# The branch for crowded experts in front of the last turn, the last down load in column quarters, the final gain multiplied before the scaling

### What does this kernel compute?

```python
h = h + mlstm_mixer(rmsnorm(h), ...)              # layer 0: 256 tokens, D = 1024
h = h + hier_moe(rmsnorm(h), ...)                 # 32 experts, hidden size 256, 2 per token
h = h + nsa_mixer(rmsnorm(h), ...)                # layer 1, attention
h = h + hier_moe(rmsnorm(h), ...)
return rmsnorm(h, final_norm)

def hier_moe(h, ...):                             # gate: two weights per token, 0 for the other experts
    def per_seq(args):
        xs, gs = args
        a = jnp.einsum('sd,edf->sef', xs, w_gate)
        u = jnp.einsum('sd,edf->sef', xs, w_up)
        hid = jax.nn.silu(a) * u * gs[..., None]
        return jnp.einsum('sef,efd->sd', hid, w_down)
```

### What was edited?

It does three things. The branch for crowded experts stands between the loop and the last turn on SP, ACT, DVE and PE, and has buffers of its own, so that the loads of the last turn can be in the ring beside it. The last down load (the second half of the columns) is issued as two of 256 columns, in rows of 1 KB; PE multiplies, ACT evicts and PE combines each by itself, the last into PSUM bank 4. At the end DVE multiplies h with the final gain for each half of the columns as soon as that half is added, and the scaling with rstd follows, tile 0 on DVE and tile 1 on ACT.

```diff
@@ SP, loads of a turn
-                                sp.dma_start(down_columns(n), src).then_inc(load_in[n % RING], 16)
+                                if m == 4:
+                                    sp.dma_start(down_columns(n), src).then_inc(load_in[n % RING], 16)
+                                else:
+                                    for c, landed in ((0, load_in[n % RING]), (1, quarter_in)):
+                                        cols = slice(c * QC, (c + 1) * QC)
+                                        sp.dma_start(down_columns(n)[:, :, :, cols], src[:, :, :, cols]).then_inc(landed, 16)
@@ SP; the same move on ACT, DVE and PE
-                turn(TURNS - 1, last=True)
                 sp.wait_ge(table_ready, layer + 1)
                 n_top = sp.value_load(table[0:1, T_COUNT:T_COUNT + 1], min_val=0, max_val=S)
                 q = extra[layer]
                 with sp.If(n_top > WIN):
...
                     sp.wait_ge(q["down"], MAX_EXTRA)
+                turn(TURNS - 1, last=True)
@@ SP, stores
-                sp.wait_ge(dve_final, t + 1)
+                sp.wait_ge(*((act_step, 4) if t else (dve_final, 3)))
                 sp.dma_start(out[0, t * P:(t + 1) * P, :], res[:, t, :]).then_inc(out_done, 16)
@@ ACT, last group
+                        if last and j == TURN - 1:
+                            act.wait_ge(half_done, p0 + QUADS)
+                            act.wait_ge(comb_done, p0 + QUADS - 2)
+                            act.activation(Y[:, j % 2, 512:512 + QC], bank[6][:, 0:QC], ACT.Copy).then_inc(y_a, 1)
+                            act.wait_ge(*down_used(layer, i, j, first))
+                            act.activation(Y[:, j % 2, 512 + QC:1024], bank[4][:, 0:QC], ACT.Copy).then_inc(y_a, 1)
+                            break
@@ ACT, end
             squares(4, junk[1])
+            act.wait_ge(rstd_ready, 5)
+            act.wait_ge(dve_final, 2)
+            act.activation(res[:, 1, :], res[:, 1, :], ACT.Copy, scale=rstd[:, 1:2]).then_inc(act_step, 1)
@@ DVE, behind each half's additions to h
+                    if layer:
+                        weigh_out(b)
+
+            def weigh_out(b):
+                dve.wait_ge(gfin_in, 16)
+                cols = slice(b * LC, (b + 1) * LC)
+                if b == 0:
+                    dve.wait_ge(h_ready, 14)
+                else:
+                    mean_square(4)
+                    dve.wait_ge(h_ready, 16)
+                for t in range(T):
+                    ins = dve.tensor_tensor(by_k(res[:, t, cols]), h_cols(t, b), by_k(gfin[:, cols]), ALU.mult)
+                ins.then_inc(dve_final, 1)
@@ DVE, end
-            mean_square(4)
             dve.wait_ge(rstd_ready, 5)
-            dve.wait_ge(gfin_in, 16)
-            for t in range(T):
-                dve.scalar_tensor_tensor(by_k(res[:, t, :]), h[:, t, :, :], rstd[:, t:t + 1], by_k(gfin), ALU.mult, ALU.mult).then_inc(dve_final, 1)
+            dve.wait_ge(dve_final, 2)
+            dve.tensor_scalar(res[:, 0, :], res[:, 0, :], rstd[:, 0:1], None, ALU.mult).then_inc(dve_final, 1)
@@ PE, last group
-                            for b in range(2):
+                            for b, at, width, y_bank in ((0, 0, LC, 5), (1, LC, QC, 6), (1, LC + QC, QC, 4)):
                                 n = moe_load(layer, j, 4 + b, first)
-                                arrived(pe, n, i)
+                                if y_bank == 4:
+                                    pe.wait_ge(quarter_in, 16 * (layer + 1))
+                                else:
+                                    arrived(pe, n, i)
+                                cols = slice(at - b * LC, at - b * LC + width)
                                 for f in range(FT):
                                     for r in range(GROUP):
-                                        ins = mm(bank[5 + b][r * WIN:(r + 1) * WIN, :], hidT[:, f, r * WIN:(r + 1) * WIN],
-                                                 down_columns(n)[:, r, f, :], start=(f == 0), stop=(f == FT - 1))
+                                        ins = mm(bank[y_bank][r * WIN:(r + 1) * WIN, 0:width], hidT[:, f, r * WIN:(r + 1) * WIN],
+                                                 down_columns(n)[:, r, f, cols], start=(f == 0), stop=(f == FT - 1))
...
-                                combine_last(b)
+                                combine_last(at, width)
```

More of the change, by code:

```diff
@@ L63 @@
 LC = 512
+QC = 256
 LOAD = KT * LC
@@ L304, in build @@
         ex_row = sb("ex_row", [P, WIN])
+        x_up = [cut(2048 * i, 2048 * (i + 1), ("p (k f) -> p k f", {"k": KT})) for i in range(2)]
+        x_down = cut(4096, 6144, ("p (f d) -> p f d", {"f": FT}))
+        x_win = cut(6144, 6400, ("p (k n) -> p k n", {"k": KT}))
+        x_sel = cut(6400, 6464, ("p (t n) -> p t n", {"t": T}))
+        x_GT, x_Y = cut(6464, 6720), cut(6720, 7744)
         ex7 = [cut(512 * i, 512 * i + MAX_EXTRA * NE, ("p (x e) -> p x e", {"e": NE})) for i in range(3)]
@@ L312, in build @@
         used = sem("used")
-        half_done = sem("half_done")
+        half_done, quarter_in = sem("half_done"), sem("quarter_in")
         comb_half = sem("comb_half")
@@ L494, in load_moe @@
             def load_moe(layer):
-                base = L_MOE[layer]
                 def downs(e, n):
@@ L563, in load_moe @@
                 with sp.If(n_top > WIN):
-                    sp.wait_ge(used, 2 * (base + LOADS * QUADS - N_SPARE))
+                    sp.wait_ge(spare_used, 4 * (layer + 1))
+                    sp.wait_ge(spare2_used, 4 * (layer + 1))
                     sp.wait_ge(q["table"], 1)
@@ L569, in again @@
                         for m, w in enumerate((moe_w_gate, moe_w_up)):
-                            sp.dma_start(ring[:, m, 0:LOAD // 2], w[layer, ds(e, 1)].rearrange("o (p k) f -> p (o k f)", k=KT)).then_inc(q["w"], 16)
-                        sp.dma_start(pair_down(2)[:, 0, :, :], moe_w_down[layer, ds(e, 1)].rearrange("o (f p) d -> p (o f) d", p=P)).then_inc(q["w"], 16)
+                            sp.dma_start(area[:, 2048 * m:2048 * (m + 1)], w[layer, ds(e, 1)].rearrange("o (p k) f -> p (o k f)", k=KT)).then_inc(q["w"], 16)
+                        sp.dma_start(x_down, moe_w_down[layer, ds(e, 1)].rearrange("o (f p) d -> p (o f) d", p=P)).then_inc(q["w"], 16)
                     again(0)
@@ L1152, in moe, with select @@
                 p0 = QUADS * layer
-                def select(row, b, n, inc, count):
+                def select(row, dst, n, inc, count):
                     for t in range(T):
-                        for m, dst in ((0, Sel[:, b, t, 0:n]), (1, Sel2[:, t, 0:n])):
-                            inc(dve.tensor_scalar(dst, row, vals[:, m, t:t + 1], rstd[:, t:t + 1], ALU.is_equal, ALU.mult))
+                        for m, out_of in ((0, dst), (1, Sel2)):
+                            inc(dve.tensor_scalar(out_of[:, t, 0:n], row, vals[:, m, t:t + 1], rstd[:, t:t + 1], ALU.is_equal, ALU.mult))
                     count()
-                    return dve.tensor_tensor(Sel[:, b, :, 0:n], Sel[:, b, :, 0:n], Sel2[:, :, 0:n], ALU.add)
+                    return dve.tensor_tensor(dst[:, :, 0:n], dst[:, :, 0:n], Sel2[:, :, 0:n], ALU.add)
                 def window(i, j):
@@ L1170, in moe @@
                 steps[0] += 2 * T
-                select(slots[:, 0:P], 0, P, lambda ins: ins.then_inc(dve_step, 1),
+                select(slots[:, 0:P], Sel[:, 0, :, :], P, lambda ins: ins.then_inc(dve_step, 1),
                        lambda: dve.wait_ge(dve_step, steps[0])).then_inc(sel_ready, 1)
@@ L1213, in turn @@
                             row = slots[:, ds((i * TURN + j + 1) * P, P)]
-                            select(row, (j + 1) % 2, P, inc, count).then_inc(sel_ready, 1)
+                            select(row, Sel[:, (j + 1) % 2, :, :], P, inc, count).then_inc(sel_ready, 1)
                             window(i, j + 1)
@@ L1226, in turn @@
                         if ahead:
-                            dve.wait_ge(half_done, p0 - layer + j + 1 + TURN * i)
+                            dve.wait_ge(half_done, p0 + j + 1 + TURN * i)
                         else:
@@ L1255, in xstep @@
                     dve.wait_ge(q["step"], n[0])
+                dve.wait_ge(spare_used, 4 * (layer + 1))
                 bc = lambda v: v.rearrange("p (o e) -> p o e", o=1).to_broadcast([P, MAX_EXTRA, NE])
@@ L1298, in again @@
                     count()
-                    select(ex_row[:, :], 0, WIN, inc, count).then_inc(q["sel"], 1)
+                    select(ex_row[:, :], x_sel, WIN, inc, count).then_inc(q["sel"], 1)
                     dve.wait_ge(q["gather"], j + 1)
@@ L1302, in again @@
                         ks = slice(b * KT // 2, (b + 1) * KT // 2)
-                        dve.tensor_tensor(xwin[:, 0, ks, 0:WIN], bank[5 + b][:, 0:KT // 2 * WIN].rearrange("p (k n) -> p k n", k=KT // 2),
```

(51 more changed lines are left out.)

### What did one profiled run look like?

The page is one execution under the profiler, slowest core; times in us unless marked ns, Lnnn a source line. Parts: engine busy times, 40 slices in busy tenths (PEclk is TensorE's granted clock), DMA queues, the critical chain, the costliest instruction groups (busy, mean ns, idle before and its releaser), DMA issues.

```text
span 747.7 us, 12246 instructions
## 1 busy us (share of the span) xinstructions
PE 624.8 (84%) x5128; PEld 416.3 (56%) x5128; DVE 279.4 (37%) x634; ACT 197.4 (26%) x465; POOL 7.9 (1%) x13
## 2 busy tenths in 40 slices
PE   7999999999877595775999989999999868586573
PEld 6987887645544252431788866677655435243330
DVE  5574275632211211103845558864532220211113
ACT  5354462011110110101713449861211010010101
POOL 0000000000000000000000000000000000000000
PEclk9999999999988888988999999999999989798998
DMA  9969349699999999999978735025599999999992
GB/s 322 387 184 394 114 187 350 263 418 415 420 414 417 420 414 420 416 407 345 314 172 219 287 138 202 1 62 220 205 423 414 419 416 415 421 414 417 419 400 107
DMA packets 67458, 239.17 MB, mean 320 GB/s; under 512 B 14152, under 2 KB 18384, under 8 KB 51024
## 3 DMA queue, kind: packets, MB, share of 16 engines
q1 hardware_dynamic: 67408, 238.45, 82.8%
HBM read 237.40 MB, written 1.05 MB: 319 GB/s over the span
## 4 chain that ended last, share of the span: by engine, by line
PE 45%; issue 31%; DMA 16%; DVE 5%; ACT 1%; SPq 1%; DVEq 0%; POOLq 0%; POOL 0%; ACTq 0%
DMA ring<-in_moe_w_down 16%; PE banks L1603 15%; PE banks L1872 4%; PE banks L1648 3%; PE banks L1570 3%; PE banks L1828 3%; PE banks L1779 2%; PE banks L2057 2%; PE banks L2075 1%; PE banks L1944 1%; PE banks L2093 1%; PE banks L1791 1%; DVE ring_r L444 1%; DMA ring<-in_mlstm_w_in 1%; PE banks L1703 1%
## 5 line engine op out<-in xcount | busy, mean ns | idle before, releaser
L1828 PE MATMUL banks<-ring,xT 128*32 128x256 f32 x2048 | 134.6, 421 | 45.7 <-DMA ring<-in_moe_w_gate 44.4
L1828 PEld LDWEIGHTS banks<-ring,xT 128*32 128x32 f32 x2048 | 74.3, 121 | 106.4 <-issue 74.4
L1165 DVE TENSOR_TENSOR xT<-banks,gains 128x512 f32<-128x512 f32 x16 | 11.1, 692 | 183.7 <-PE banks L1779 183.7
L1779 PEld LDWEIGHTS banks<-area,h 128*128 128x128 f32 x512 | 59.4, 192 | 8.4 <-issue 6.6
L1872 PE MATMUL banks<-ring,area 128*32 128x512 f32 x320 | 43.6, 694 | 22.1 <-DMA ring<-in_moe_w_down 20.7
L766 ACT ACTIVATE xT<-banks,gains 128x128 f32<-128x128 f32 x64 | 18.3, 369 | 160.4 <-PE banks L1779 160.4
L1779 PE MATMUL banks<-area,h 128*128 128x128 f32 x512 | 60.2, 276 | 0.1
L1603 PE MATMUL banks<-ring_r,xs_wide 128*128 128x512 f32 x144 | 56.1, 390 | 0.0
L1791 PE MATMUL banks<-area 128*128 128x512 f32 x112 | 51.8, 605 | 0.0
L444 DVE TENSOR_TENSOR ring_r<-ring,hi_A 128x1024 fp32r<-128x1024 f32 x32 | 38.8, 1223 | 29.6 <-ACT hi_A L438 29.6
L438 ACT ACTIVATE hi_A<-ring 128x1024 fp32r<-128x1024 f32 x32 | 33.7, 1056 | 39.4 <-PE banks L1603 22.6
(11 more groups left out here) (289 smaller groups left out, 971.8 us busy)
## 6 DMA issues: line engine op xcount, KB each, us to landing
ring<-in_moe_w_gate SPq DMA_DIRECT2D x32, 2048.0 KB, 18.6
ring<-in_moe_w_up SPq DMA_DIRECT2D x32, 2048.0 KB, 17.0
ring<-in_moe_w_down SPq DMA_DIRECT2D x24, 2048.0 KB, 20.7
ring<-in_mlstm_w_in SPq DMA_DIRECT2D x5, 2048.0 KB, 20.9
area<-in_moe_w_down SPq DMA_DIRECT2D x4, 2048.0 KB, 14.8
ring<-in_kv_w SPq DMA_DIRECT2D x3, 2048.0 KB, 19.9
ring<-in_mlstm_w_out SPq DMA_DIRECT2D x2, 2048.0 KB, 13.0
area<-in_moe_w_down SPq DMA_DIRECT2D x4, 1024.0 KB, 8.6
```

Source lines behind the costliest of these rows:

```text
L1165: dve.tensor_tensor(xwin[:, j % 2, KT // 2:KT, :], bank[6][:, :].rearrange("p (k n) -> p k n", k=KT // 2), gains[:, G_MOE + layer, KT // 2 ...
L1779: ins = mm(bank[5 + k // 4][:, k % 4 * P:(k % 4 + 1) * P], h[:, t, k, :], Sel[:, j % 2, t, :], start=(t == 0), stop=(t == T - 1))
L1828: ins = mm(bank[4][r * WIN:(r + 1) * WIN, m * F:(m + 1) * F], xwin[:, j % 2, k, r * WIN:(r + 1) * WIN], w[r][:, k, :], start=(k == 0), sto ...
```

### How fast was the old version?

| | |
|---|---|
| time, median of 3 | 748.86 us (748.71 to 749.49) |
| profiled execution | 749.58 us, span 747.7 us, mean granted TensorE clock 0.943 |
| busy share | PE 84%, DVE 37%, ACT 26%, POOL 1% |
| DMA queue | 82.8% of 16 engines' span, 319 GB/s of HBM reads over the span |
| load rate 300 to 320 us (rows of 4 and 8 KB) | 416 GB/s |
| load rate 720 to 730 us (last down halves, rows of 2 KB) | 388 GB/s |
| load rate 367.5 to 372.5 us (key/value weights, rows of 1 KB) | 349 GB/s |
| granted TensorE clock 340 to 350, 350 to 360, 360 to 380 us | 0.93, 0.66, 1.00 |

### Did it help?

Change in run time: -0.69%.

| | before | after |
|---|---|---|
| time, median (lowest to highest) | 749.30 us (748.71 to 751.61, 6 runs) | 745.05 us (744.11 to 746.29, 6 runs) |
| ratio of the times | | 0.9931, 95% interval 0.9908 to 0.9954 |
| profiled execution, its span | 749.58 us, 747.7 us | 745.74 us, 743.9 us |
| DMA queue, PE busy | 82.8%, 84% | 83.6%, 85% |

The kernel is faster by 4 to 5 us.

A forecast was written before the change was run, and what follows sets the result against it. Weight loads were taken to bound both expert layers until the last down load lands, then the chain of short operations. 4.2 + 1.7 - 0.5 + 1.7 + 1.2 = 8.3 us, from 748.86 to 740.5; 740.8 us said, range 737.8 to 744.6.

The forecast's parts named there:

- The stall of layer 0: TensorE's 4.21 us of issue before its transposes, after layer 0's last additions to h, would go: 4.2 us gained.
- hidden in front of the last turn: Before the last turn, the moved stall would meet 6.29 us of idle time ending with a gate load, costing nothing.
- the key/value split: In layer 0, first key/value load lands at 349.6 us; its split meets earlier transposes on ScalarE: 0.5 us off.
- The shorter last half: Last down columns, both layers: half the columns gains 2.3 us, shorter rows cost 0.6 us; 1.7 us net each.
- The early multiplication: Layer 1's end: early gain multiplication and scaling on two engines save 2.4 us, stores starting together return 1.2: 1.2 net.
- The way to the other side: Before the last turn, branch stall delays loop exit; late ring releases open over 4 us load gaps: about 750 us; slower 0.04.

### Why the prediction had the right sign and too large a sum

Main cause of the measured outcome: TensorE's jump over the code for crowded experts held it up behind layer 0's experts, where nothing hid it. Its idle time before the transposes was 5.54 us (4.21 us of it "issue" behind the additions to h) and is 0.78 us after. In front of the last turn the jump costs TensorE nothing that shows: layer 1's first gate products there begin 9.96 us behind the last down products of the turn before, against 9.93 us. With the branch moved and nothing else changed, the kernel took 744.39 us (0.993 of before, 0.9907 to 0.9954), as much as the full change gained (745.05 us, 0.9931). With TensorE's branch alone moved it took 745.38 us. With the skipped code cut to one wait, and the test left behind the last turn, the idle time was 0.79 us and the time 743.76 us (0.9906). So it is the length of the skipped code, not the wait or the test. In the gap of the kernel before, between 352 and 354 us, stands an instruction load of 16 KB, which the kernel with the short code doesn't have there. By the Trainium skill (Runtime: NRT & Kernel Launch, Instruction fetch mechanics) a taken branch to code that is not in the fetched window makes the sequencer load it before it goes on; the trace agrees, with 4.21 us of issue for the long jump and 0.04 us for the short one.

Step by step, from a forecast of 8.3 us in the sum (740.8 us said) to 4 to 5 us measured:

- **The stall of layer 0, 4.2 us gained and hidden in front of the last turn, less 0.5 us for the key/value split: right in kind, both terms too small.** The key/value stage starts at 353.74 us instead of 359.18 us, 5.4 us earlier. TensorE's idle time before the transposes shrank by 4.76 us. The transposes took 1.97 us instead of 3.67 us: behind the long idle time the granted clock was 0.50, without it 1.00. The forecast has no term for these 1.7 us. Against that, the first key/value products now wait 2.16 us for the split of their inputs instead of 0.56 us, 1.6 us more where 0.5 us were taken off. With only the branch moved the same three come to 4.75 + 1.70 - 1.23 = 5.2 us, and the stage starts 5.3 us earlier. That the forecast for layer 0 also comes to 5.4 us (4.2 - 0.5, and 1.7 for the quarters, which gained nothing) is chance. So is what became of it: in the profiled execution the clock was at 0.66 between 371 and 376 us and 1.7 us went back, so 3.7 us reached layer 1.
- **The shorter last half, 1.7 us net in each layer: this is the step that failed.** It priced the quarters as if the last load went on setting the end. With halves and the branch moved, the half of layer 1 waits only 0.26 us for its load, against 1.63 us before; in layer 0 it did not wait even before. Then quarters are two serial rounds of 2.64 us on TensorE, since it waits for each eviction before it goes on to the next products, against one round of 4.69 us. From the first half's products to the additions to h it took 10.08 us with quarters and 9.69 us with halves: 0.4 us lost in layer 1. It is the same without any branch and so without a late load: 10.08 us with quarters, 9.71 us with halves. In layer 0, up to the transposes, it took 10.83 us against 10.61 us: 0.2 us lost. Of the forecast 3.4 us nothing was there. The kernel with halves took 744.39 us. No run has the products of both quarters in front of the combines.
- **What the jump does to the loads: missed.** Each kernel with TensorE's long jump has one load of layer 1's last turn 1.2 to 1.5 us late. Before, it was the last half; with the branch moved it is the down load of the first group, the gate or the up load of the second. From the last turn's first gate products to those of the last half it took 51.99 us before, 52.10 us with the branch moved, and 50.73 us with the short jump. As the loads set the pace there, the delay stays on the path wherever it falls: moving the branch gains nothing in layer 1, and the wait that the quarters were to shorten moved away with it. That the instruction loads hold up one of the DMA engines fits this; no run shows single engines, so it is not shown.
- **The early multiplication, 1.2 us net: right in kind, half in size.** From the additions to h to the end it took 10.36 us before, and 9.71 us after. The scaling ends 1.55 us sooner, where 2.4 us were forecast, and 0.9 us is given back behind it, as the two stores start together (1.2 us forecast). What was mis-sized is the pair of multiplications: it took 2.06 us instead of 1.3 us, and 2.12 us for the first half of the columns, where no GpSimd instruction ran. Beside it rstd took 1.46 us instead of 0.70 us. The Trainium skill (SBUF — State Buffer, Who interferes with whom) has DVE instructions with two inputs in SBUF contend with GpSimd instructions that read SBUF; the trace agrees, with rstd at 0.70 us where no such instruction ran beside it. That cost nothing here: rstd ended at 738.25 us, the multiplications at 738.68 us.
- **The way to the other side, a stall that piles up in front of the last turn and opens a gap in the loads: did not happen.** TensorE waited for the gate load in every variant, for 4.6 to 6.3 us.

The profiled pair adds up: 3.67 us earlier at the last turn, 1.50 us lost to the late load, 0.99 us won from the first half's products to the additions (11.07 us to 10.08 us; the before figure held 1.63 us of waiting), 0.65 us won behind: 3.8 us, the difference of the spans. So behind the start of the last turn the change won 0.1 us, where 2.9 us were forecast.

Still open: what quarters and early multiplication together are worth in the whole time. By the stretches above it is 0.65 - 0.4 - 0.2 us, next to nothing. The spread of about 2 us between executions, with the attention stage at 109.3 or 111.6 us depending on its stretches at the lower clock, hides it.

### What carries over to other kernels?

Look for "issue" time on the chain just behind a branch: skipped code can cost microseconds even if it is never run, and it is to be put where the engine waits for something else, or kept short. Such a gap can cost more than its own length, as the work behind it ran at the lower clock here. Before a last load is split finer, ask what sets the end once the other parts of the change are in: with the load on time, finer pieces only add serial rounds of products, eviction and combine. A delay moved within a stretch that loads pace is not removed.

### What did the runs show of the hardware that was not expected?

- A skipped branch on TensorE made its idle time 5.54 us with the long body, and 0.79 us with a body of one wait, as with no branch at all. Behind the long idle time the granted clock was 0.50, and 16 transposes took 3.67 us instead of 1.97 us.
- The long jump goes with one weight load 1.2 to 1.5 us late in the same turn, in a stretch where the queue moves about 415 GB/s.
- rstd (128x2) on GpSimd took 1.46 us beside a DVE multiplication of two SBUF tiles, and 0.70 us alone.
- A scaling of 128x1024 by a column took 0.75 us on DVE and 1.15 us on ACT; a multiplication of two SBUF tiles of 128x512 took 1.03 us on DVE, and the addition of a PSUM bank to an SBUF tile of that size 0.65 us.
